# Whole weight matrices and key caches loaded in four DMAs of a quarter of the columns each

## The diff under test

Six kinds of load (the key caches of both layers, the query and output weights, and all of the MLP's) are issued as four DMAs, each with a quarter of the columns of every row. A contiguous piece in DRAM is then 1 KB (512 B for the key cache of layer 1) and no two pieces of a DMA adjoin. Each DMA adds 16 to the semaphore, and the waits ask for 64 a load. The value caches, the QKV weights and the key and value weights of layer 1 stay as they were. The lines left out below make the same replacement.

```diff
+class Quarters(Sig):
+    def up(self):
+        return self.sem, self.step // 4
...
+        def qsig(name):
+            return Quarters(es.enter_context(nc.semaphore(name)), 64)
...
-        ck_in, cv_in = dsig("ck_in"), dsig("cv_in")
+        ck_in, cv_in = qsig("ck_in"), dsig("cv_in")
...
-        wo_in = [dsig("wo_in%d" % i) for i in range(2)]
+        wo_in = [qsig("wo_in%d" % i) for i in range(2)]
...
-        w1_in = [dsig("w1_in%d" % i) for i in range(2)]
-        w2_in = [dsig("w2_in%d" % i) for i in range(2)]
+        w1_in = [qsig("w1_in%d" % i) for i in range(2)]
+        w2_in = [qsig("w2_in%d" % i) for i in range(2)]
...
         def gpsimd_program(e):
+            def load_quarters(dst, src, into):
+
+                n = dst.shape[-1] // 4
+                for i in range(4):
+                    e.dma_start(out=dst[:, :, i * n:(i + 1) * n], in_=src[:, :, i * n:(i + 1) * n]).then_inc(*into.up())
+
...
             def load_cache(u):
                 if u:
                     e.wait_ge(pv_done.sem, pv_done.at(L0["cache_done"][u - 1] + 1))
-                e.dma_start(out=CK[:], in_=cakt_d[u]).then_inc(*ck_in.up())
+                load_quarters(CK[:], cakt_d[u], ck_in)
                 e.dma_start(out=CV[:], in_=cavx_d[u]).then_inc(*cv_in.up())
...
-                        e.dma_start(out=Wo[0][:], in_=wao_d).then_inc(*wo_in[0].up())
+                        load_quarters(Wo[0][:], wao_d, wo_in[0])
...
-                    e.dma_start(out=W1[0][0][:], in_=wff1_d[0, 0]).then_inc(*w1_in[0].up())
+                    load_quarters(W1[0][0][:], wff1_d[0, 0], w1_in[0])
...
-                    e.dma_start(out=W2[0][0][:], in_=wff2_d[0, 0]).then_inc(*w2_in[0].up())
+                    load_quarters(W2[0][0][:], wff2_d[0, 0], w2_in[0])
...
```

More of the change, by code:

```diff
@@ L413, in build_nc @@
         o_in = [dsig("o_in%d" % i) for i in range(3)]
-        wo_in = [dsig("wo_in%d" % i) for i in range(2)]
+        wo_in = [qsig("wo_in%d" % i) for i in range(2)]
         oadd_done = [sig("oadd_done%d" % i) for i in range(2)]
-        w1_in = [dsig("w1_in%d" % i) for i in range(2)]
-        w2_in = [dsig("w2_in%d" % i) for i in range(2)]
+        w1_in = [qsig("w1_in%d" % i) for i in range(2)]
+        w2_in = [qsig("w2_in%d" % i) for i in range(2)]
         up_done, relu_done, h1_done, down_done, hadd_done = (
             [sig("%s%d" % (n, l)) for l in range(2)] for n in ("up_done", "relu_done", "h1_done", "down_done", "hadd_done"))
-        wq_in, q1_done, b_done = dsig("wq_in"), sig("q1_done"), sig("b_done")
+        wq_in, q1_done, b_done = qsig("wq_in"), sig("q1_done"), sig("b_done")
         wk_in = [dsig("wk_in%d" % i) for i in range(2)]
@@ L428, in build_nc @@
         g3_in, g3_done, ones1_done = [dsig("g3_in%d" % i) for i in range(2)], sig("g3_done"), sig("ones1_done")
-        ckb_in, cvb_in = dsig("ckb_in"), dsig("cvb_in")
+        ckb_in, cvb_in = qsig("ckb_in"), dsig("cvb_in")
         score1_done, bias_done, exp1_done, pv1_done = sig("score1_done"), sig("bias_done"), sig("exp1_done"), sig("pv1_done")
@@ L702, in load_w1 @@
                     e.wait_ge(up_done[l].sem, up_done[l].at(40 * (fg - 1)))
-                e.dma_start(out=W1[l][fg % 2][:], in_=wff1_d[l, fg]).then_inc(*w1_in[fg % 2].up())
+                load_quarters(W1[l][fg % 2][:], wff1_d[l, fg], w1_in[fg % 2])
             def load_w2(l, fg):
@@ L707, in load_w2 @@
                     e.wait_ge(down_done[l].sem, down_done[l].at(NT * (fg - 1)))
-                e.dma_start(out=W2[l][fg % 2][:], in_=wff2_d[l, fg]).then_inc(*w2_in[fg % 2].up())
+                load_quarters(W2[l][fg % 2][:], wff2_d[l, fg], w2_in[fg % 2])
             def squares(l, i):
@@ L740, in mlp @@
                         e.wait_ge(up_done[0].sem, up_done[0].at(120))
-                        e.dma_start(out=Wq[:], in_=wbq_d).then_inc(*wq_in.up())
+                        load_quarters(Wq[:], wbq_d, wq_in)
                         e.wait_ge(down_done[0].sem, down_done[0].at(3 * NT))
@@ L756, in load_cache1 @@
                         e.wait_ge(xt_in[s].sem, xt_in[s].at(26 if s == 0 else 25))
-                e.dma_start(out=CKB[:], in_=cbkt_d[u]).then_inc(*ckb_in.up())
+                load_quarters(CKB[:], cbkt_d[u], ckb_in)
                 e.dma_start(out=CVB[:], in_=cbvx_d[u]).then_inc(*cvb_in.up())
@@ L803, in gpsimd_program @@
                         e.wait_ge(vc_done.sem, vc_done.at(20))
-                        e.dma_start(out=Wo[1][:], in_=wbo_d).then_inc(*wo_in[1].up())
+                        load_quarters(Wo[1][:], wbo_d, wo_in[1])
                 for k in L1["norms"][g]:
@@ L813, in gpsimd_program @@
                     e.wait_ge(bias_done.sem, bias_done.at(biased[L1["head_at"][7]]))
-                    e.dma_start(out=W1[1][0][:], in_=wff1_d[1, 0]).then_inc(*w1_in[0].up())
+                    load_quarters(W1[1][0][:], wff1_d[1, 0], w1_in[0])
                 if g == L1["count"]:
                     e.wait_ge(pv1_done.sem, pv1_done.at(L1["count"]))
-                    e.dma_start(out=W2[1][0][:], in_=wff2_d[1, 0]).then_inc(*w2_in[0].up())
+                    load_quarters(W2[1][0][:], wff2_d[1, 0], w2_in[0])
             mlp(1)
```

## The computation

```python
for l in range(DEPTH):
    if l < N_A:
        q, k, v = jnp.split(rmsnorm(h, g_attn[l]) @ w_a_qkv[l], 3, axis=-1)
        q, k = rope(q, pos), rope(k, pos)                 # k and v are outputs too
        o = diff_attn_prompt(q, k, v, lam)                # samples: diff_attn_full over cache_a_k, cache_a_v and the new rows
        h = h + (rmsnorm(o, a_subln[l]) * (1.0 - lam0)) @ w_a_o[l]
    else:
        k_sh, v_sh = jnp.split(rmsnorm(h, g_kv) @ w_kv, 2, axis=-1)
        o = band_attn_prompt(rmsnorm(h, g_attn[l]) @ w_b_q[j], k_sh, v_sh, b_rel[j])   # samples: with cache_b_k, cache_b_v
        h = h + o @ w_b_o[j]
    h = h + jnp.square(jax.nn.relu(rmsnorm(h, g_mlp[l]) @ w_ff1[l])) @ w_ff2[l]
y = rmsnorm(h, g_final)
```

## Where the time went without the edit

| | |
|---|---|
| median of 3 runs | 2236.05 us (2232.94 to 2510.51) |
| profiled execution | 2240.69 us, span 2239.1 us |
| busy: PE, DVE, ACT, POOL | 84%, 35%, 34%, 29% |
| chain by engine | PE 67%, DMA 14%, DVE 6%, issue 6% |
| chain, stores of keys and values | 6% |
| chain, transposes A<-xn, A<-xa, B<-on | 3%, 2%, 2% |
| GpSimd's DMA queue (q0) | 11664 packets, 75.86 MB, 19.0% of 16 engines |
| the SP and ACT queue (q1) | 217968 packets, 81.09 MB, 17.2% |
| median to landing, transposes B<-on | 2.9 us |
| output weights, issue to landing | 16.9 us (layer 0), 16.7 us (layer 1) |
| a DMA issue on GpSimd | 0.53 to 0.61 us |

### Its profile

The page is one execution under the profiler, slowest core; times in us unless marked ns, Lnnn a source line. Parts: engine busy times, 40 slices in busy tenths (PEclk is TensorE's granted clock), DMA queues, the critical chain, the costliest instruction groups (busy, mean ns, idle before and its releaser), DMA issues.

```text
span 2239.1 us, 42656 instructions; the slowest of 8 cores (2221.0 to 2239.1 us)
## 1 busy us (share of the span) xinstructions
PE 1889.3 (84%) x14752; PEld 994.0 (44%) x14752; DVE 790.8 (35%) x1912; ACT 757.1 (34%) x1068; POOL 650.3 (29%) x1252
## 2 busy tenths in 40 slices
PE   0587789887858699999999988788756999999997
PEld 0254455444434344444444445455422444444443
DVE  1555454554434412121122434455434311111134
ACT  1354455444424321212122324555522212111132
POOL 1444444443421142423334101110001323323242
PEclk9799999999979899999999999999968999999999
DMA  9645454454552450111105452535354600303012
GB/s 238 122 90 105 92 111 92 91 103 93 92 113 47 102 90 1 38 38 38 38 8 97 71 95 60 98 66 91 73 95 92 118 1 1 76 1 76 1 66 94
DMA packets 232288, 168.58 MB, mean 75 GB/s; under 512 B 173296, under 2 KB 215312, under 8 KB 227600
## 3 DMA queue, kind: packets, MB, share of 16 engines
q0 software_dynamic: 11664, 75.86, 19.0%
q1 hardware_dynamic: 217968, 81.09, 17.2%
q10 hardware_dynamic: 2448, 8.91, 1.3%
HBM read 169.54 MB, written 32.01 MB: 90 GB/s over the span
## 4 chain that ended last, share of the span: by engine, by line
PE 67%; DMA 14%; DVE 6%; issue 6%; ACT 3%; POOL 2%; SPq 1%; DVEq 0%; POOLq 0%; ACTq 0%
PE ps L1336 20%; PE po L1318 10%; PE pf L1318 10%; DMA akv<-kv 6%; PE pf L1192 5%; PE po L1266 4%; DMA A<-xn 3%; PE pf L1385 3%; PE ps L1229 2%; PE pf L1381 2%; DMA A<-xa 2%; PE ps L1429 2%; DMA B<-on 2%; ACT pt L1161 2%; PE pf L1200 2%
## 5 line engine op out<-in xcount | busy, mean ns | idle before, releaser
L957 DVE TENSOR_TENSOR h<-ps,h 128x1024 f32<-128x1024 f32 x136 | 166.5, 1224 | 734.2 <-PE ps L1336 734.2
L1093 ACT ACTIVATE pt<-ps 128x1024 bf16<-128x1024 f32 (+2 forms) x312 | 299.7, 962 | 320.6 <-PE ps L1229 222.9
L1192 PE MATMUL pf<-wqkv,A 128*128 128x384 bf16 x1088 | 241.7, 346 | 85.5 <-DMA A<-xa 59.2
L1266 PE MATMUL po<-vx,pt 128*128 128x129 bf16 x2176 | 183.4, 230 | 81.0 <-DVE of L880 80.8
L1112 ACT ACTIVATE rl<-po 128x512 f32<-128x512 f32 (+1 forms) x160 | 84.5, 532 | 486.5 <-PE po L1318 479.9
L722 POOL TENSOR_TENSOR h1a<-rl 128x512 bf16<-128x512 f32 (+1 forms) x160 | 145.5, 912 | 254.3 <-ACT rl L1112 252.6
L722 POOL TENSOR_TENSOR h1b<-rl 128x512 bf16<-128x512 f32 (+1 forms) x160 | 144.9, 912 | 255.1 <-ACT rl L1112 254.7
L1266 PEld LDWEIGHTS po<-vx,pt 128*128 128x128 bf16 x2176 | 154.5, 103 | 139.9 <-issue 110.1
L1161 ACT ACTIVATE pt<-ps 128x768 bf16<-128x768 f32 (+2 forms) x184 | 153.3, 866 | 103.1 <-DVE ps L990 38.7
L1192 PEld LDWEIGHTS pf<-wqkv,A 128*128 128x128 bf16 x1088 | 86.1, 100 | 178.9 <-issue 142.9
L624 POOL TENSOR_TENSOR kv<-tc,ts 128x128 f32<-128x128 f32 x136 | 61.7, 454 | 341.2 <-DVE ts L860 269.6
(11 more groups left out here) (135 smaller groups left out, 2464.1 us busy)
## 6 DMA issues: line engine op xcount, KB each, us to landing
akv<-kv SPq DMA_DIRECT2D x136, 128.0 KB, 2.6
y<-ys SPq DMA_DIRECT2D x17, 512.0 KB, 2.6
cv<-cavx POOLq DMA_DIRECT2D x8, 1040.0 KB, 15.4
ck<-cakt POOLq DMA_DIRECT2D x8, 1024.0 KB, 10.3
w1a<-w_ff POOLq DMA_DIRECT2D x4, 2048.0 KB, 20.3
w2a<-w_ff POOLq DMA_DIRECT2D x4, 2048.0 KB, 13.9
w1b<-w_ff POOLq DMA_DIRECT2D x4, 2048.0 KB, 15.6
w2b<-w_ff POOLq DMA_DIRECT2D x4, 2048.0 KB, 20.1
```

The costliest lines, as they stand in the source:

```text
L957: e.tensor_tensor(h[:, t, :], PS[k % 2][:].rearrange("p a n -> p (a n)"), h[:, t, :], ALU.add).then_inc(*hadd_done[l].up())
L1093: e.activation(out=PT[g % 3][:, :, 0:n], in_=PS[g % 2][:, :, 0:n], func=AF.Exp, scale=0.125).then_inc(*exp_done.up())
L1192: ins = e.matmul(PF[:, q % 2, 0:384], A[:, kc, t * 128:(t + 1) * 128], W[u % 2][:, kc, :], start=(kc == 0), stop=(kc == 7))
L1266: ins = e.matmul(PO[:, i, a * 129:a * 129 + 129], pt[:, a, c:c + 128], vx[:, 2 * st["i"] + b, 1 - a:130 - a], start=(st["first"] and b == ...
```

## Expected

TensorE should bound layer 0's attention, but SP-queue stores waiting behind cache loads stop it. Gross gain 63 us less 8 us of costs: 2236 - 63 + 8 = 2181 us, 8 in 10 between 2120 and 2250 us.

## Timing with the edit

New time over old: 1.0085, so slower.

The changed kernel takes 1.0085 times the time of before, 95% interval 1.0054 to 1.0116: about 2255 us against 2236. It is slower, by a little under one per cent. The forecast was 2181 us. (Medians in this text can hold executions in which one die ran at a lower clock; the ratios leave them out.)

A forecast was written before the change was run, and what follows sets the result against it.

The forecast's parts named there:

- What bounds the kernel at a cache load: Layer 0's attention: SP stores wait behind long rows of GpSimd's load, stopping VectorE then TensorE; 8.5 us lost a stretch.
- 34 were forecast: Layer 0's attention: eight stretches at cache loads lose 68 us; half expected back, 34 us.
- the loads were taken to last as long as before: Cost side of the sum: only three more GpSimd issues a load and weights landing some us later, 8 us together.
- weights that land some us later: Weight loads: later landing, counted with GpSimd's further issues at the cache loads as 8 us together.
- The term for GpSimd: Three more DMAs a load, about 0.6 us each; perhaps 0.6 us of path at each of 8 cache loads.
- The transposes at the ends of the attentions: At 758 and 1626 us: 12.31 and 26.96 us fall towards 2.9 us, gaining 9 and 10 us.
- The 10 us for similar waits near 638 and 1709 us: Some waits like the transposes', near 638 and 1709 us, may give 10 us more.
- The way to the other side that was named: GpSimd writes 512 or 1,024 short-row descriptors a call; at 4 us, rotations stall 16 us a head; near 2300 us.
- The milder miss: At the DMA engines: many short rows still go in one turn, nothing comes back, time stays near 2236 us.

## Afterwards

### Why the prediction was wrong

**What bounds the kernel at a cache load: right.** The prediction read the 10 us of TensorE idle in 25 us around a cache load as stores and transposes of the SP queue waiting behind long rows of GpSimd's load. With the same four DMAs a load in contiguous pieces of 8 KB (4 KB for layer 0's key caches), the first attention's projections ended at 600.0 us in place of 627.3, a gain of 27 us where 34 were forecast. With the value caches split as well, in rows of 1,040 bytes, the longest store beside a cache load took 7.9 us, against 14.4 before and 13.0 in the changed kernel (means over the loads of heads 1 to 7 on eight cores). So long rows of the load do hold the stores. That fits the Trainium skill, "DMA: Bandwidth & Descriptors", "Queues, rings and completion order", by which a DMA engine goes round between its queues and changes only at packet boundaries. These runs don't show single turns, only that the landings of stores follow.

**The step that failed: the loads were taken to last as long as before.** This is the main cause of the outcome: in rows of 1 KB the packets of the same bytes take the DMA engines about 1.6 times as long, and a load lands 1.2 to 1.4 times as late. The sum put a shorter wait for the stores against "weights that land some us later", and had no term for the engines' own time with short rows. For both caches of a head, 2.11 MB, GpSimd's queue took 11.4 us of all 16 engines before, and 14.6 us with the key cache, half of the bytes, in rows of 1 KB; with the value cache in short rows too it took 18.2 us, and with the key cache in pieces of 4 KB 12.3 us (means over the loads of heads 1 to 7 on eight cores). From the first call to the value cache's landing it was 15.0 us before, 18.5 in the changed kernel and 15.6 in long pieces. A weight matrix of the MLPs, all of it in short rows, took 17.3 us of the engines in place of 10.6, and landed after 18.6 us in place of 13.7. Over the whole kernel the queue's share rose from 19.0% to 26.4%.

The stores and transposes behind a load gained little by that: on the slowest core a store still took up to 16.2 us. TensorE's idle time in the 27 us from the start of the cache loads of heads 1 to 7 went from 57.3 to 54.6 us, and to 38.4 with the long pieces. The first attention, up to its last projection, won 2.9 us and not 34. With the same number of DMAs, the pieces' length makes about 45 us: the ratio to the kernel before is 1.0085 in rows of 1 KB and 0.988 in long pieces, the latter twice. Making GpSimd as slow as with the short rows, in the long pieces, brought it only to 0.9905, so its calls are the smaller part. What in the short rows takes the engines' time isn't shown: rows of 2 KB, half as many, cost nearly as much (14.4 us for both caches, 15.4 for a weight).

The Trainium skill, "DMA: Bandwidth & Descriptors", "Why small descriptors are slow (HBM only)", gives a fixed 3 cycles for each packet beside one cycle for 32 bytes. By it a row of 1 KB would take 35 cycles for 32 of data, an estimate of 9% more, and by the 512 bytes that it is once cast, 19 for 16, an estimate of 19%. The weight matrix in such rows took the engines 17.3/10.6 here, which is 63% more: the measurement is the larger and decides.

**The term for GpSimd was mis-sized, and put in the wrong stage.** The prediction took 0.6 us an issue and charged 8 us in all, at the cache loads and for later weights. A call takes 0.74 us for a key cache and 0.88 us for a weight, where each was 0.53 to 0.63 with long rows. The place that it missed is the start of each MLP: GpSimd issues two weight loads ahead of the first squares of the MLP's activations, now eight calls. The changed kernel's core 0 at the start of MLP 1, lines of GpSimd, ScalarE and TensorE from the timeline (start us, us, engine, line, op, what; idle before and its releaser):

```profile
1763.39 3.55 POOL L621 DMA_DIRECT2D w1b<-w_ff  x4
...
1766.93 3.48 POOL L621 DMA_DIRECT2D w2b<-w_ff  x4
1770.43 6.03 POOL L738 TENSOR_TENSOR h1a<-rl 128x512 bf16<-128x512 f32 x6
1771.57 0.60 ACT L1128 ACTIVATE rl<-pf 128x512 f32<-128x512 f32 x1 [8.21 <-POOL h1a L738]
...
1772.31 6.57 PE L1334 MATMUL pf<-A,w1a 128*128 128x512 bf16 x16 [3.16 <-ACT rl L1128]
```

And the kernel before, same core and place:

```profile
1742.54 0.58 POOL L703 DMA_DIRECT2D w1b<-w_ff  x1
...
1743.12 0.54 POOL L708 DMA_DIRECT2D w2b<-w_ff  x1
1743.66 5.19 POOL L722 TENSOR_TENSOR h1a<-rl 128x512 bf16<-128x512 f32 x5
...
1744.69 3.62 PE L1318 MATMUL po<-A,w1a 128*128 128x512 bf16 x16
1744.96 0.60 ACT L1112 ACTIVATE rl<-pf 128x512 f32<-128x512 f32 x1 [2.45 <-POOL h1a L722]
```

Seven microseconds of issues, where it was 1.1, hold the squares. ScalarE has two buffers for its results and stops for 8.21 us, TensorE for 3.16 us, and the next 16 matmuls take 6.57 us where 16 take 3.6. The windows of the same core show why (us, PE busy, PEld, DVE, ACT, POOL, granted clock, DMA, GB/s):

```profile
1763.00:1769.00 6.00, 6.00 (x29) 2.60 (x27) 1.28 (x1) 0.36 (x1) 6.00 (x8) 1.00 0.76 89
1769.00:1772.30 3.30, 0.16 (x1) 0.02 (x1) 0.00 (x0) 0.60 (x1) 3.28 (x4) 0.88 1.38 173
1772.30:1778.88 6.58, 6.57 (x17) 2.37 (x18) 0.00 (x0) 2.39 (x4) 5.19 (x6) 0.54 1.34 224
```

TensorE worked without a gap at a granted clock of 1.00, then idled, and the clock fell: it was 0.54 over the next 6.58 us, so nearly all of them at the lower level of 1.2 GHz. The kernel before has no such gap there, and a clock of 1.00. Pause and slow matmuls make about 6 us on this core. In the mean of the eight cores, the two MLPs lost 7.4 and 5.2 us. With the weights loaded whole again they took 477.0 and 472.1 us (478.2 and 472.1 before); with four calls a load in long pieces, 478.3 and 472.8; with these and GpSimd held 1.3 us longer a load, 481.0 and 476.6. So the calls' length explains most of MLP 1's loss and about half of MLP 0's. With two DMAs a load of half the columns (rows of 2 KB), MLP 1 is back at 472.2 us and MLP 0 takes 485.9, but for another reason. In its first 60 us TensorE idles 0.4 us, and from 400 us on 10.7 us (5.3 before). There a transpose waits beside the load of layer 1's query weights, which lands after 19.7 us in place of 13.7: on core 0 the chain has 13.19 us for it, and at most 4.00 before. In the changed kernel the idle time is 4.7 us in the first 60 us (none before, 2.8 with the long pieces and a slower GpSimd) and 6.3 us from 400 us on. What makes the other 2 us at the start isn't settled.

**The transposes at the ends of the attentions: half right.** The one at 758 us was forecast to fall from 12.31 us to about 3; it fell to 7.89, with one of 11.41 behind it, and its stage gained 7.0 us of the 9 forecast. At 1626 us the transpose of 26.96 us went from the chain, and the output weight's landing was named as what would end the wait next. It did, but later: the chain holds 16.50 us for the last of its quarters, issued after 2.6 us of other calls. The wait for layer 0's first output projection grew by 5.1 us for the same reason (20.5 to 25.6), and attention 1 lost 3.7 us where 10 were to be won. The 10 us for similar waits near 638 and 1709 us didn't come either: at 638 us a store of 27.61 us gave way to the output weight's 20.64 us, and the transpose at 1709 us, 11.91 us before, takes 12.56.

**The way to the other side that was named** was slow calls of GpSimd, of 4 us each. They grew to 0.88 us. The right engine for part of the loss, but far too large a price for a call, and looked for at the rotations and not in the MLPs. The milder miss, nothing comes back and the time stays near 2236 us, is the nearest to the 2255 us, but by luck: it had the engines take many short rows in one turn, while the stores do land sooner once the value caches have short rows too (7.9 us for the longest beside a load, 14.4 before). No rival stood for the DMA engines' time.

### What to carry to other kernels

Splitting a large load so that small transfers of another queue get through is worth trying where the chain shows them landing together with the load. Keep the contiguous pieces long: here pieces of 8 KB of the weights and 4 KB of layer 0's key caches (2 KB of layer 1's) gave 1.2%, where rows of 1 or 2 KB of the same bytes cost 0.5 to 0.9%. Other lengths, and value caches in long pieces, weren't run. Before splitting, add up two prices: the queue's share of the DMA engines after the split, and the calls that the issuing engine makes ahead of work which a pipeline waits for.

### What the runs showed of the hardware that was not expected

- For loads from DRAM that cast fp32 to bf16, rows of 1 KB and 2 KB made a weight of 2.10 MB take 17.3 and 15.4 us of all DMA engines, against 10.6 us whole and 11.1 us in pieces of 8 KB. For both caches of a head it was 14.6 us with the key cache in rows of 1 KB, 14.4 us in rows of 2 KB, 12.3 us in pieces of 4 KB and 11.4 us whole. It doesn't go by the number of descriptors. The bytes' landing is later by less: 18.6, 19.1, 13.2 and 13.7 us after the first call of the weight, in rows of 1 and 2 KB, in pieces of 8 KB and whole.
- A DMA call on GpSimd took 0.53 to 0.63 us with 128 long pieces, 0.74 us with 512 rows of 1 KB and 0.88 us with 1,024: about 0.14 us for the 512 further rows.
- 3.16 us without work for TensorE at the start of an MLP cost about as much again in the matmuls behind them (16 in 6.57 us in place of 3.6), at a granted clock of 0.54 where it had been 1.00.
- Pieces of one load on the queue hold another queue's stores by their length: the longest store beside a cache load took 14.4 us with all of it in rows of 16 KB and more, and 7.9 us with all of it in rows of 1 KB, though the second load keeps the engines busy for longer.
